# State space part of a hybrid decoder layer cut into pieces behind 24 chunks of the input projection, with a scan in place and x put out to DRAM

**Trace summary.** One profiled execution on the slowest core, in us unless ns is written; L12 is line 12 of the kernel. 1 busy time (PEld: TensorE's weight loads), 2 busy tenths in 40 slices (PEclk: granted clock), 3 DMA queues, 4 the chain that ended last, 5 costly groups with the idle time before them and its releaser, 6 DMA issues.

```text
span 2477.5 us, 42547 instructions
## 1 busy us (share of the span) xinstructions
PE 2212.7 (89%) x15405; PEld 1989.9 (80%) x15405; DVE 1208.8 (49%) x1794; ACT 740.7 (30%) x945; POOL 304.7 (12%) x588
## 2 busy tenths in 40 slices
PE   5879999999988886734999969999999999999996
PEld 2368888888875553623999959999999999999995
DVE  4733333222234443441665476664566456546664
ACT  0022232222314442002322244432333233323323
POOL 0205545000011111011000020000010001001102
PEclk8689999999998887566999979999999999999999
DMA  9888898887868774225567614545554565365441
GB/s 270 314 285 263 269 291 263 257 252 246 251 215 319 274 274 152 94 65 147 154 194 201 164 51 119 152 124 161 157 152 128 144 170 146 109 176 147 128 127 56
DMA packets 585908, 462.11 MB, mean 187 GB/s; under 512 B 16978, under 2 KB 511538, under 8 KB 585506
## 3 DMA queue, kind: packets, MB, share of 16 engines
q1 hardware_dynamic: 577899, 438.26, 58.4%
q0 software_dynamic: 4672, 15.44, 1.7%
q10 hardware_dynamic: 3264, 7.44, 0.9%
HBM read 437.51 MB, written 23.58 MB: 186 GB/s over the span
## 4 chain that ended last, share of the span: by engine, by line
PE 78%; DVE 8%; DMA 7%; issue 3%; ACT 2%; SPq 2%; POOL 1%; DVEq 0%; ACTq 0%; POOLq 0%
PE bank L934 21%; PE bank L935 20%; PE bank L936 20%; DMA ring<-in_w_ada 5%; PE bank L885 3%; DVE wL L1503 1%; PE bank L1048 1%; PE bank L1119 1%; PE bank L998 1%; PE bank L983 1%; PE bank L859 1%; PE bank L1179 1%; PE bank L1175 1%; PE bank L1032 1%; PE bank L920 1%
## 5 line engine op out<-in xcount | busy, mean ns | idle before, releaser
L934 PE MATMUL bank<-hH,wH 128*128 128x320 f32 x2432 | 765.5, 315 | 27.9 <-DVE hL L1959 17.3
L935 PE MATMUL bank<-hL,wH 128*128 128x320 f32 x2432 | 755.4, 311 | 0.0
L936 PE MATMUL bank<-hH,wL 128*128 128x320 f32 x2432 | 755.3, 311 | 0.0
L934 PEld LDWEIGHTS bank<-hH,wH 128*128 128x128 f32 x2432 | 459.6, 189 | 89.7 <-issue 67.7
L1498 DVE TENSOR_TENSOR wL<-ring,wH 128x2048 fp32r<-128x2048 f32 (+3 forms) x208 | 391.4, 1882 | 267.0 <-ACT wH L1224 267.0
L935 PEld LDWEIGHTS bank<-hL,wH 128*128 128x128 f32 x2432 | 460.5, 189 | 0.0
L936 PEld LDWEIGHTS bank<-hH,wL 128*128 128x128 f32 x2432 | 460.2, 189 | 0.0
L1224 ACT ACTIVATE wH<-ring 128x2048 fp32r<-128x2048 f32 (+3 forms) x208 | 330.0, 1587 | 380.9 <-PE bank L936 376.2
L1503 DVE TENSOR_TENSOR wL<-pring,wH 128x2048 fp32r<-128x2048 f32 x64 | 172.9, 2703 | 373.5 <-ACT wH L1229 373.5
L934 PE MATMUL bank<-fH,wH 128*128 128x320 f32 x704 | 218.7, 311 | 11.2 <-DVE fL L1992 11.2
L935 PE MATMUL bank<-fL,wH 128*128 128x320 f32 x704 | 218.1, 310 | 0.0
(11 more groups left out here) (384 smaller groups left out, 2788.1 us busy)
## 6 DMA issues: line engine op xcount, KB each, us to landing
ring<-in_w_ada SPq DMA_DIRECT2D x96, 1024.0 KB, 9.8
ring<-in_w_up SPq DMA_DIRECT2D x88, 1024.0 KB, 5.7
pring<-in_w_in SPq DMA_DIRECT2D x64, 1024.0 KB, 7.4
kpage<-in_cache_k SPq DMA_DIRECT2D x64, 512.0 KB, 5.5
vpage<-in_cache_v SPq DMA_DIRECT2D x64, 512.0 KB, 5.4
ring<-in_w_down SPq DMA_DIRECT2D x32, 768.0 KB, 4.9
ring<-in_w_down SPq DMA_DIRECT2D x32, 640.0 KB, 4.5
ring<-in_w_out SPq DMA_DIRECT2D x16, 1024.0 KB, 6.0
```

Source lines behind the costliest of these rows:

```text
L934: t.matmul(acc, a[:, k, :], high[:, k, :], start=(k == 0), stop=False)
L935: t.matmul(acc, a[:, k, :], low[:, k, :], start=False, stop=False)
L936: last = t.matmul(acc, b[:, k, :], high[:, k, :], start=False, stop=(k == K - 1))
```

**Timings so far.**

| | us |
|---|---|
| three runs | 2463.82, 2465.64, 2480.63 |
| median of the runs | 2465.64 |
| profiled execution | 2479.11 |
| its span, from the first instruction to the last | 2477.5 |

**Computes.**

```python
mod = silu(c) @ w_ada + b_ada                 # six modulation vectors
h   = x * (1 + sc1) + sh1
q, k, v, u, ga, gb = split(h @ w_in)          # 4 x 1024 columns, two gates of 2048
att = stick_breaking(q, k, v, paged cache)    # 8 heads, 1024 past rows per sample
# state space branch: 64 groups x 16 channels, 64 complex states per group
bu  = einsum(u, b_bar);  h_t = lam_bar * h_{t-1} + bu_t     # started from h0
y_s = real(einsum(h, c)) + d_skip * u
y_s = gelu(y_s);  y_s = y_s * sigmoid(y_s @ w_glu + b_glu)
merged = sigmoid(ga) * (att @ w_att_br) + sigmoid(gb) * (y_s @ w_ssm_br)
x = LN(alpha * x + (1 + g1) * (merged @ w_out));  ConvFFN;  LN
```

**Modification.**

- The ada units are no longer one per chunk: `units_of` puts 2, 2, 1, 1 ahead of four gate chunks, 2 ahead of each u chunk and none ahead of chunks 40 to 63. From there on the landing buffers `ring` are free, and `U` and `G` lie there.
- x is put out to DRAM (`x_d`, 2.62 MB) in iteration 8 of SP's loop and brought back, with the `ytk` rows, between the first and the second round of attention; its room holds the buffers of the state space part meanwhile. DVE waits for it ahead of the output stage.
- Behind each of the chunks 40 to 63 stands a slot of the state space part on PE, ACT and DVE. Slots 0 and 1: the six turns of u; 2: the turns of h0; 3: the first loads; 4 to 7: `flip_in` of two batches each; 5 to 8: `into_state` of two batches; 9: the swap, now six tiles; 10: joining in pairs on DVE, with the imaginary half on POOL; 12 to 16: three scan steps each, in place in `G` (`Z`, `Us`, `Hs` and the copies into them are gone); 17: the odd pieces; 18: the last states; 19: their turns; 20 to 23: the output products of two batches each. The projection's loop is written out chunk by chunk.
- SP issues the loads of u rows, W1 and Pt between the w_in loads; the tap loads `Kt` move to POOL's queue, with the stores of states and y ahead of attention's work. Twelve turns (v and k) remain behind the last chunk.
- In attention, ACT reads the third K page and DVE the fourth page ahead of their `softplus`.

The core of the diff (left out are memory addresses, the removed lines of the old part, and the code of DVE's pieces, which is the old one with `G` in place of `Z`):

```diff
+    units_of = []
+    for n in range(GLU):
+        first = units_of[-1].stop if n else 0
+        units_of.append(range(first, first + ((2, 2, 1, 1)[n % 4] if n < PROJ else 2 if n < PROJ + KA else 0)))
...
+    SLOT0 = PROJ + KA
+    IN0, SWAP, SCAN0, FIN, OUT0 = 4, 9, 12, 19, 20
+    SWAPS = [(n, min(n + 12, GROUPS)) for n in range(0, GROUPS, 12)]
...
-            for i in range(GLU // 4):
-                for m in range(4):
-                    load_unit(i * UNITS + (UNITS1 + m), m, i + 2 * UNITS, m)
-                    n = i * 4 + m + 2
-                    if n < GLU:
-                        load_proj(n, m % 2, column(n))
...
+            def load_weights(b):
+                sp.wait_ge(S["g_done"], b + 1)
+                sp.dma_start(W1[b % 2][:], w1_d[b].rearrange("p (g m) -> p g m", m=P)).then_inc(w1_landed[b % 2], 16)
+
+            def load_powers(b):
+                sp.wait_ge(S["y_done"], b + 1)
+                sp.dma_start(Pt[b % 2][:], p_d[b].rearrange("p (g m) -> p g m", m=P)).then_inc(pt_landed[b % 2], 16)
...
+            for n in range(GLU):
+                for x in units_of[n]:
+                    load_unit(UNITS1 + x, x % RING, block_of(x), x % UNITS)
+                if n + 2 < GLU:
+                    load_proj(n + 2, n % 2, column(n + 2))
+                if n == 8:
+                    sp.wait_ge(S["h_ready"], KD)
+                    sp.dma_start(x_d, xT[:].rearrange("p k t -> p (k t)")).then_inc(S["x_spilled"], 16)
...
+                if n >= SLOT0:
+                    state_loads(n - SLOT0)
...
+            def load_taps(b):
+                pool.wait_ge(S["y_done"], b + 1)
+                for s_ in range(CHUNK):
+                    a_ = (CHUNK - 1 - s_) * GC
+                    pool.dma_start(Kt[b % 2][:, s_, :], taps_d[a_:a_ + P, b * P:(b + 1) * P]).then_inc(kt_landed[b % 2], 16)
...
+            for b in range(BATCHES):
+                pool.wait_ge(S["y_read"], b + 3)
+                pool.dma_start(y_chunks[:, :, b * P:(b + 1) * P], Yt[b % 2][:].rearrange("c s g n -> c s (g n)")).then_inc(y_stored[b % 2], 16)
+                if b + 2 < BATCHES:
+                    load_taps(b + 2)
...
+            def state_slot(s):
+                if s == 0:
+                    for a_ in acc_free:
+                        pe.wait_ge(a_, nth_pair(SLOT0) + 1)
+                    turn(rows[0:4])
...
+                if IN0 <= s < IN0 + BATCHES // 2:
+                    for e in range(2):
+                        flip_in((s - IN0) * 2 + e)
+                if IN0 < s <= IN0 + BATCHES // 2:
+                    for e in range(2):
+                        into_state((s - IN0 - 1) * 2 + e)
+                if s == SWAP:
+                    swap_halves()
...
+                if s >= OUT0:
+                    for e in range(2):
+                        out_of_state((s - OUT0) * 2 + e)
...
+            for n in range(GLU):
+                for x in units_of[n]:
+                    ada_unit(x % RING, (UNITS1 + x) // RING * 16 + 16, block_of(x), x % UNITS)
+                product(n, n % 4, KD, n // 2, hH, hL, (S["h_ready"], 0) if n == 0 else None, first=early if n < 2 else 0)
...
+                if n >= SLOT0:
+                    state_slot(n - SLOT0)
...
                 if front:
                     read_page(0)
                     read_page(1)
+                if front:
+                    read_page(2)
                 if back:
                     softplus()
                 if front:
-                    read_page(2)
                     read_page(3)
                     read_page(4)
```

More of the change, by code:

```diff
@@ L221, in hybrid_step @@
+    Yt = [at(f"Yt{i}", [CT, CHUNK, GB, GC], r_x + i * 4096) for i in range(2)]
+    ytk = at("ytk", [P, 3, SW], r_h + 5 * AW * 4)
     ypre = [at(f"ypre{i}", [P, T], r_vtok + i * CH) for i in range(2)]
@@ new lines, in _ @@
+            g.affine_select(out=swap[:], in_=swap[:], compare_op=ALU.not_equal, fill=1.0, base=GS,
+                            pattern=[[-1, P]], channel_multiplier=1).then_inc(S["swap_ready"], 1)
+            pool.wait_ge(S["flips_read"], f + 6)
+            store_rows(u_tok[0:NP], u_tok[NP:T], stage, "u_stored")
+            for b in range(BATCHES):
+                pool.wait_ge(uraw_landed[b // 2 % 2], b // 4 * 32 + 32)
+                pool.wait_ge(S["ug_flipped"], b + 1)
+                alone(pool)
+                for gg in range(POOL_GROUPS):
+                    last = g.tensor_copy(Ug[b % 2][:, gg, :].rearrange("c (s n) -> c s n", n=GC), Uraw[b % 4][:, :, gg * GC:(gg + 1) * GC])
+                last.then_inc(S["ug_ready"], 1)
@@ new lines, in into_state, with swap_halves @@
+            def into_state(b):
+                pe.wait_ge(S["u_ready"], b + 1)
+                pe.wait_ge(w1_landed[b % 2], b // 2 * 16 + 16)
+                pe.wait_ge(S["g_read"], b + 1)
+                for gg in range(GB):
+                    last = t.matmul(bank[5 + b % 2][:, gg * CT:(gg + 1) * CT], W1[b % 2][:, gg, :], U[:, b * GB + gg, :], start=True, stop=True)
+                last.then_inc(S["g_done"], 1)
+            def swap_halves():
+                pe.wait_ge(S["swap_ready"], 1)
+                pe.wait_ge(S["g_read"], BATCHES + 2)
+                for n, (first, end) in enumerate(SWAPS):
+                    if n >= 4:
+                        pe.wait_ge(S["g_read"], BATCHES + 2 + n - 3)
+                    t.matmul(bank[4 + n % 4][:, 0:(end - first) * CT], swap[:], G[:, 0, first:end, 1:CT + 1], start=True, stop=True).then_inc(S["g_done"], 1)
@@ L1123, in _ @@
-            flip_in(0, 0)
-            with pe.Fori(0, BATCHES // 2 - 1) as i:
-                for e in range(2):
-                    into_state(i, i * 2 + e, e)
-            into_state(BATCHES // 2 - 1, BATCHES - 2, 0)
-            into_state(BATCHES // 2 - 1, BATCHES - 1, 1, last=True)
-            pe.wait_ge(S["swap_ready"], 1)
-            pe.wait_ge(S["g_read"], BATCHES + 2)
-            for n in range(GROUPS * CT // 512):
-                if n >= 2:
-                    pe.wait_ge(S["g_swapped"], n - 1)
-                t.matmul(bank[n % 2][:], swap[:], G[:, 0].rearrange("p g c -> p (g c)")[:, n * 512:(n + 1) * 512],
-                         start=True, stop=True).then_inc(S["g_done"], 1)
@@ L1668, in start_stream @@
                     split_low(n0 + c, c, ks[c])
-            def proj_pass(i, last=False):
-                for m in range(4):
-                    if not (last and m >= 2):
-                        split_proj(i * 4 + (m + 2), m % 2)
-                ada_out(i + 2 * UNITS, i + 2 * UNITS)
-            with dve.Fori(0, GLU // 4 - 1) as i:
-                proj_pass(i)
-            proj_pass(GLU // 4 - 1, last=True)
+            rows = list(proj_turns())
+            l_re, l_im, l_neg = (lam8[:, n, :] for n in range(3))
@@ new lines, in scan_step @@
+            def scan_step(n):
+                z, to = 2 * n, 2 * n + 2
+                own.mark(v.tensor_tensor(t1[:], G[:, :, :, z], lam16[:, 0, :].unsqueeze(1).to_broadcast([P, 2, GROUPS]), MUL))
+                for half in range(2):
+                    own.mark(v.tensor_tensor(t2[:, half, :], G[:, 1 - half, :, z], lam16[:, 1 + half, :], MUL))
+                own.settle()
+                own.step(v.tensor_tensor(t1[:], t1[:], t2[:], ADD))
+                own.step(v.tensor_tensor(G[:, :, :, to], G[:, :, :, to], t1[:], ADD))
@@ L1681, in _ @@
             own.step(v.tensor_scalar(mod[:, SC2:, :], mod[:, SC2:, :], 1.0, None, ADD))
-            f = flips[0]
-            for m in range(4):
-                dve.wait_ge(gate_stored[m], 16 * (2 * KD // 4))
-            read_turns(proj_turns())
+            read_turns(rows[6:])
             dve.wait_ge(S["u_stored"], 32)
```

539 lines of the change are left out of this document (259 added, 280 removed).

**After the run.** New time over old: 0.9616, so faster.

The changed kernel takes 2375.83 us (median of three runs: 2373.00, 2375.83 and 2379.66) against 2469.76 us of the kernel before (four runs in the same set); the ratio is 0.9616, with a 95% interval of 0.9567 to 0.9665. A fourth run of the changed kernel, in a slow state with a mean granted clock of 0.73, took 2768.66 us and is left out. The forecast was 2375 us, 90 us less. The profiled execution has a span of 2371.2 us, 106.3 us less than the one of before (2477.5).

The account below looks back on a forecast made before the run. TensorE was taken to bound the projection, transfers closely second, and DVE's scan to run while TensorE idled. Removal -171, front +53, slots +42, attention -6 and -8 sum to -90 from the median 2465.6: 2375 us, range 2350 to 2405.

Parts of the forecast that it names:

- Removal: State space stretch between attention and the ytk turns, 983.6 to 1155.5 us, goes: -171 us.
- The front: Chunks 0 to 39 take on the moved ada units and x put out: +53 us, from 28 to 77.
- two bounds this close do not overlap ideally: Gate chunks: TensorE's 38.6 and the transfers' 39.2 us per four chunks were taken as 40.5, +33 us over 8 groups.
- rival 1: The front stays bound by TensorE, costing 28 us in place of 53: 2350 us; chance 0.20.
- x put out: Store of x to DRAM in the front, 2.62 MB, 8.4 us of the DMA engines: +6 us, ends 0 and 9.
- The slots: Chunks 40 to 63 with state space pieces: 173.8 products, 55.6 pieces, 14 waits, 243 us in all: +42, from +34 to +64.
- at 2.4 GHz since they stand between products: State space pieces on TensorE in the slots run at the high clock, together 55.6 us.
- Attention: Start of attention -6 us (fewer turns, no wait for u's store) and its loop -8 us over 8 rounds.
- about 1 us of each round stays won: Attention's loop: reading the third K page ahead of softplus removes its flip's 2.85 us wait; -8 us over 8 rounds.
- the reload of x: In attention, x and ytk (3.9 MB) come back between pages loaded a round ahead: costs nothing; without that cover 9 us.
- Rival 2: Queues weigh more: some 14 slots wait 3 us each (+40), front at its upper end (+20): 2435 us; chance 0.13.
- Rival 3: Slower by the clock: waits between products drop TensorE to 1.2 GHz; 18 of 64 such products give 2505 us; chance 0.06.

Follow-up runs that it names:

- run 1: Changed kernel with each ada unit of the projection loading only half of its 1 MB, TensorE's work the same; span 2352.6 us against 2371.2.
- run 4: Kernel before with only the ada units moved and the projection's loop written out, x not put out; 2467.96 us, ratio 0.9991.
- run 7: Changed kernel with POOL's tap loads issued ahead of the store of y's rows; span 2370.6 us against 2371.2.
- run 6: Changed kernel with slot 3's loads on SP issued after the w_in load of chunk 46; span 2372.6 us against 2371.2.
- run 10: Changed kernel with x reloaded behind attention's loop, w_in ahead of slot 3's loads, taps first, and small products of slots 5 to 8 in half runs; 2352.92 us, 0.9540.
- run 3: Changed kernel with the third and fourth K pages read behind softplus again, as in the kernel before; 2376.16 us, ratio 0.9627.
- runs 11 and 12: Kernel before with 8 or 16 unused transposes (about 1.1 or 2.2 us) on TensorE ahead of attention's loop; 2473.4 and 2469.3 us, single runs.
- run 5: Changed kernel with the load of x moved from between attention's first two rounds to behind the loop; span 2366.6 us against 2371.2.

**Why the prediction was right, and where it was not.**

**The whole** lay 0.8 us from the forecast, and that close by luck: two errors met. On the scale of the profiles the change was -106.3 where the sum had -90, 16.3 short; and the profile of before, from whose rows the sum was made, lay 13.5 above the median that the sum was subtracted from.

**Removal**: -171 forecast, -171.8 measured. The chain of waits had given both ends.

**The front**: +53 forecast, +37.1 measured. This is the term that was mis-sized. The step that failed is "two bounds this close do not overlap ideally": I took 40.5 us a group over TensorE's 38.6 and the transfers' 39.2, and 10.2 a u chunk. Measured are 38.8 and 9.8; run 1 puts TensorE's need at 38.3 and 9.5, so what the transfers add to the larger bound is 0.5 a group, and not the 1.3 that I put on 39.2. Part of the miss is the base: 36.3 was the shortest group, the mean is 37.1. In the gate chunks the transfers carried more than 313 GB/s of a full share, 315 at 0.97 (325), which makes 37.7 us for the 12.26 MB, so both bounds lay below my number. In the u chunks they carried less, 307 at 1.01 (304, or 10.4 us a chunk), and still a chunk took 9.8; that the two chunks of prefetch covered the rest there is likely but not shown. So rival 1 came about: run 4, without x, has its 28 (+27.7). x put out cost 6.1 to 7.3 us for 6 forecast, and 9.8 for a second store. The Trainium skill (Perfetto Trace Analysis, Engine Utilization, Roofline) has 358 GB/s as a core's share; the front's stretches stayed below it, at 307 to 315. By the estimate of 34 us a group that the prediction made from the Trainium skill's figure TensorE would be the bound, and run 1 bears that out.

**The slots**: +42 forecast (243 us), 245.9 measured (546.58 to 792.5), without the turns' wait of 1.68 us for y (1.5 forecast): +43.2. The pieces hold: the bare product is 7.04, 0.2 less than the 7.24 that was read with an ada unit on either side; slots 10 to 18 are exactly that, so DVE is covered as forecast, and POOL's half, for which I had put about 1 us, costs nothing. Above 24 x 7.04 + 55.6 = 224.6 lie 21.3 us, where the sum had 14 of waits and 4.8 in the product. They lay mostly where the prediction had put them: in slots 21 and 23 (the taps, 4.5 and 1.7 by run 7), in the swap (2.00 in the rows above), in slot 5 behind late w_in (5.8 by run 6, though there given back in the slots beside it). But that the clock would fall in slots 5 to 7 I had not: "at 2.4 GHz since they stand between products" was wrong there, 1.6 us in each of slots 6 and 7 (13.48 for 7.04 + 1.18 + 3.66) and 3.5 us in all by run 10.

**Attention**: -14 forecast, -14.6 measured (-10.3 + 1.7 - 6.0), for the wrong reason in a large part of it. The start gave -8.6 with y's wait, for -6. But the -8 of the loop was put down to the third page's flip: its wait went, and the scores took the same wait, as run 3 shows; "about 1 us of each round stays won" was wrong, it is less than half a us. The rounds became shorter together with the low clock falling elsewhere in them, which a delay alone does in the kernel before (runs 11 and 12: -10.6). That the place of the low clock is the cause is the reading that fits all these traces; nothing here set the clock by itself. And the reload of x, costed at nothing, cost 5 us in the second round (run 5): SP's queue had x, issued at 828.58 us and 17.6 us on its way, ahead of seven K pages, issued from 830.18 on, and the cover of a round ahead was not enough. Without cover I had written 9. Why the start of the changed kernel always leads to the shorter rounds (in all ten runs with its code) and that of the kernel before to the longer ones stays open: the delay was tried at two sizes only.

**The rivals.** Rival 2, the queues, came about in slots 5, 21 and 23, with some 12 us (5.8, 4.5, 1.7) in place of 40, of which removing the 5.8 won nothing by itself (run 6); its upper end of the front did not come about. Rival 3, the clock, did not: products ran at 1.00 in the front and in the scan's slots. The Trainium skill (TensorE: Matmul & The Clock Gate, HAM oscillation) has waits for data make the next burst slow; the trace agrees behind the two longest waits in the slots (2.40 and 3.07 us; behind the second the output products start 0.43 us apart and not 0.22), and not behind the swap's 2.00; so there were at most two falls of that kind, not 24. The one behind the 2.40 us, in slot 5, came only during into_state, so the cause of the falls in slots 6 and 7 may share in it: there the clock fell with no wait.

**What to carry to other kernels.**

When work is moved under an engine that bounds, price it by that engine's own need and by the transfers' need, and take the larger, with little on top if buffers run two steps ahead: in the gate chunks 38.8 was measured at 38.3 and 37.7 (12.26 MB at 325 GB/s). Read the need as a mean over several groups: here one group was 0.8 us below it. A wait that is taken away at one instruction is worth little until the trace says what is late behind it: the third page's flip and the scores waited for the same ACT. In a queue of transfers put what is needed last behind what is needed next, as x behind the pages, y's rows behind the taps; these two, w_in ahead of slot 3's loads and shorter runs of small products gave about another 19 us (run 10: the ratio to the kernel before went from 0.9616 to 0.9540).

**What the runs showed of the hardware.**

The clock fell to 1.2 GHz while TensorE was never idle, at runs of narrow work: 16 flips of 40 x 40 and 32 products of 40 columns, 5.2 and 5.1 us together, between products of 320 columns. In slots 6 and 7 of the changed kernel it was 0.50 for 3 to 4 us from near the end of each such run (612.60 to 617.8, 626.08 to 631.1) on. Windows of two us, and one over slot 8:

```profile
614.00:616.00 2.00, 2.00 (x21) 2.00 (x20) 1.03 (x1) 1.59 (x3) 0.91 (x4) 1.00 0.00 0
...
618.00:620.00 2.00, 2.00 (x9) 2.00 (x9) 1.41 (x7) 0.00 (x0) 0.00 (x0) 0.50 0.77 225
...
622.00:624.00 2.00, 2.00 (x16) 2.00 (x15) 0.00 (x0) 0.00 (x0) 0.00 (x0) 1.00 1.09 312
...
628.00:630.00 2.00, 2.00 (x20) 2.00 (x20) 1.55 (x1) 1.07 (x3) 0.00 (x0) 1.00 0.00 0
...
632.00:634.00 2.00, 2.00 (x9) 2.00 (x8) 0.00 (x0) 0.00 (x0) 0.00 (x0) 0.50 0.81 231
...
636.00:638.00 2.00, 2.00 (x16) 2.00 (x15) 0.00 (x0) 0.00 (x0) 0.00 (x0) 1.00 1.03 298
...
636.00:648.00 12.00, 12.00 (x91) 12.00 (x90) 3.09 (x3) 2.24 (x2) 0.00 (x0) 1.00 0.65 173
```

With the same work in runs of 2.6 us, in the middle of a product and behind it, it stayed at 1.00 (run 10); and so it did in slot 8, where the 32 products stand alone (639.45 on, 3.66 us). And the length of a round of attention went with where in it the low clock fell: the same loop took 30.7 us a round, or 28.4 and 29.5 in turn. With 1.1 us of useless work ahead of the loop seven rounds of the kernel before took 199.2 us in place of 209.8.
